# A decoder step on eight cores: the first norm by Ln and Exp with its squares on two engines, parameters loaded first, and the last state update moved behind the scaled rows

## The chip, the cores and the metric

The kernel runs on all 8 cores of one Trainium2 chip (two dies, cores 0 to 3 and 4 to 7). Each core runs the same program on its own data, and no core waits for another. The metric is the device time in microseconds of the slowest core. Engines are named TensorE (PE), VectorE (DVE), ScalarE (ACT), GpSimd (POOL) and SyncE (SP), which issues the loads.

## The reference, cut to what matters

One inference step of a two-layer decoder: an RWKV-7 time mixer and a Conformer convolution, each followed by a gated ConvFFN, with a root-mean-square norm before and after each part. The change touches two places of layer 0, its first norm and the end of the time mixer's scan:

```
def _rmsnorm(x, g):
    xf = x.astype(jnp.float32)
    y = xf * lax.rsqrt(jnp.mean(xf * xf, axis=-1, keepdims=True) + NORM_EPS)
    return (y * g.astype(jnp.float32)).astype(x.dtype)
...
    h = _rmsnorm(x, p['norm_gain'][i, 0])
...
        s = (s * w_t[:, :, None, :] + sa[..., None] * b_t[:, :, None, :]
             + v_t[..., None] * k_t[:, :, None, :])
        return s, jnp.einsum('bhij,bhj->bhi', s, r_t)
...
    y = ((y - mu) * lax.rsqrt(var + LNX_EPS)).reshape(B, T, C)
    y = y * lnx_w.astype(jnp.float32) + lnx_b.astype(jnp.float32)
    bonus = (jnp.sum(rh * kh * r_k.astype(jnp.float32), axis=-1, keepdims=True) * vh).reshape(B, T, C)
    out = ((y + bonus).astype(x.dtype) * g) @ wo
```

There are 1,024 channels, 16 heads of 64, 512 prompt tokens and 8 sample tokens per core.

## The kernel before

Everything is fp32. `x` lies with channels on the partitions: `xT` has 8 slices (kt = 0 to 7) of 128 channels by 522 token columns (`W1`), loaded in four pieces of two slices each. Each engine's program is written out by hand in one order, and the engines meet at semaphores.

The start. ScalarE squares the 8 slices into `sq` (L1032). TensorE multiplies each by a matrix of 1/1024 into the PSUM tile `norm`, two halves of 261 columns per slice (`halves`, L599; one such fp32 matmul shows as two records), so that every partition holds the mean square of every token. ScalarE takes the root of the two halves into `rrow` (L1036), VectorE the reciprocals (L1392). Then VectorE makes the normed rows `h`, two slices at a time: x times gain times `rrow` (L1398), the shift column (L1400), and the differences `xx` of neighbouring tokens (L1403). The gain lies in `par`, the table of parameters. TensorE's next tile is `lwa`, the first low-rank product: per slice it multiplies `h` by `wa1` and `xx` by `scaled`. `wa1` is the first half of weight piece `l0` (columns 0 to 1023), and `wa2`, used later by `lora2`, is the second. `scaled` is `wa1` times mixing parameters, made by GpSimd in two products (L1795) once `par` and `l0` have landed. Behind `lwa` TensorE runs the projections `k`, `v` and `r` without a dependence on anything but these rows and weights.

SP's queue issues the loads in a fixed order: the four pieces of x, `l0` (1,024 KB), `par` (384 KB), `k0` (1,024 KB), `con` (constants), `k1`, `k2`, the state, and the rest behind semaphores that say that a slot is free.

The end of the scan. The time mixer runs over 9 chunks q. In each, TensorE forms `Rm`, `SA` and the state's increment `S{q}` in PSUM banks, and VectorE updates the state `S` by it (`state(q)`: an addition, L1558, and a product with the decay at the chunk's end, L1560). For the three chunks whose rows the core keeps, VectorE also centers and gates the rows (`y_gate`, L1531), and once ScalarE has taken the norm's scale by Ln and Exp (L1183, L1185), `y_scale` multiplies by it (L1540) and adds the bonus into `yg` (L1543), in two halves of four slices each. TensorE's output projection (`down`, L879) waits for the first half of the last chunk's `yg` (`z_last` 1) and from its third piece on for the second. ScalarE rounds the first FFN weights (L1252) and VectorE takes the remainder (L1615) after both halves.

Of the kernel before, what the change touches and what calls it, by code (L numbers as in the profile page):

```python
# [175 lines left out]
def build(nc, a, out):  # L176
    with ExitStack() as ctx:
# [190 lines left out]
        def wide(name, m=slice(0, P)):  # L368
# [3 lines left out]
                 "full", "mean_set", "eps_set", "column_zero", "pads_zero", "scaled_ready", "x_sq", "norm_root", "h_done", "xx_done", "xk_done", "mixed", "vec_done", "hwa_ready", "hg_ready", "k_sq", "k_copied", "lora_done", "cum_ready",  # L372
# [90 lines left out]
        def _(eng):  # L463
            def load(dst, src, s):
                eng.dma_start(dst, src).then_inc(s, 16)  # L465
# [12 lines left out]
            weights(INDEX["l0"])  # L478
            load(par[:], a["par"], sm["par_in"])
            weights(INDEX["k0"])  # L480
            load(con[:], a["con"], sm["con_in"])
# [105 lines left out]
        def _(pe):  # L587
# [21 lines left out]
            for kt in range(KT):  # L609
                pe.wait_ge(sm["x_sq"], kt + 1)  # L610
                ins = halves("norm", mean[:], sq[:, kt, 0:W1], kt == 0, kt == KT - 1)
# [3 lines left out]
            need("l0")  # L615
# [29 lines left out]
            def lora2(n):  # L645

                begin(f"w{n}")
                begin(f"a{n}")
                pe.wait_ge(sm["hwa_ready"], 1)
                for j, name in enumerate((f"w{n}", f"a{n}")):  # L650
                    r = slice(LW * j, LW * j + LW)
                    full(halves(name, wa2[r, n * P:(n + 1) * P], hwa[r], True, True))
# [358 lines left out]
        def _(act):  # L1011
# [11 lines left out]
            def tables(name):  # L1023

                nc.scalar.preload_act_table_set(name)  # L1025

            tables("sqrt_and_others")
            act.wait_ge(sm["eps_set"], 3)
            for kt in range(KT):
                if kt % 2 == 0:  # L1030
                    act.wait_ge(xt_in[kt // 2], 16)
                f(sq[:, kt, 0:W1], xT[:, kt, 0:W1], ACT.Square).then_inc(sm["x_sq"], 1)  # L1032
            take("norm")
            for z in range(2):
                c = slice(HALF * z, HALF * z + HALF)
                f(rrow[:, c], ps[:, at("norm") + 512 * z:at("norm") + 512 * z + HALF], ACT.Sqrt, bias=eps(0)).then_inc(sm["norm_root"], 1)  # L1036
            act.wait_ge(sm["norm_root"], 2)
            act.sem_inc(freed[PLACE["norm"]], 1)

# [8 lines left out]
            def key_norms(n):  # L1048

                act.wait_ge(sm["norm_max"], n + 1)  # L1050
                f(rinv, rinv, ACT.Ln).then_inc(sm["norm_root"], 1)
                act.wait_ge(sm["norm_root"], 3 + n)
                f(rinv, rinv, ACT.Exp, scale=-0.5).then_inc(sm["norm_done"], 1)
# [318 lines left out]
        def _(dve):  # L1372
# [14 lines left out]

            dve.wait_ge(sm["par_in"], 16)
            for z in range(2):
                dve.wait_ge(sm["norm_root"], z + 1)  # L1390
                c = slice(HALF * z, HALF * z + HALF)
                seq(v.reciprocal(rrow[:, c], rrow[:, c]))  # L1392
            after()
# [197 lines left out]
            for q in range(STEPS):  # L1591
                copy(Rm, f"Rm{q}")
                if q - 1 in OWN:
                    y_gate(q - 1)
                copy(SA, f"SA{q}")
                if q < LAST:
                    masked(MkT, f"Mk{q + 1}", "strict")
                if q - 1 in OWN:
                    y_scale(q - 1)
                if q == LAST:  # L1600
                    y_gate(q)
                state(q)
                if q + 1 in OWN:
                    own_masks(q + 1)
                    bonus_rows(q + 1)
            y_scale(LAST)

# [152 lines left out]
        def _(pool):  # L1760
# [30 lines left out]
            pool.wait_ge(w_in[SLOT[INDEX["l0"]]], 16)  # L1791
# [166 lines left out]
```

## Time and profile before

| | before |
|---|---|
| median of 2 timed runs | 703.1 us (701.47 and 704.72) |
| profiled execution, its own time | 700.62 us |
| span of its slowest core (core 3) | 698.8 us |
| spans of all cores | 687.9 to 698.8 us |
| TensorE busy on core 3 | 642.1 us (92%) |
| VectorE, ScalarE, GpSimd busy | 368.9, 347.6, 45.1 us |
| DMA | 116.44 MB, mean 167 GB/s |

A row of the timeline gives the start in microseconds from the span's start, the length, the engine, the line, the operation with its output and inputs, how many instructions are merged in it, and in brackets how long the engine had been idle and what ended that. A chain row gives start, length and what the chain was doing. "PEclk" is the granted clock of TensorE, 1.00 being 2.4 GHz and 0.50 being 1.2 GHz. All rows are of core 3, the slowest, where nothing else is said.

### The profile page before, as it was taken

How to read it: one execution, taken by the hardware profiler on the slowest of the kernel's cores; microseconds unless marked ns; L12 is line 12 of the kernel's file. 1: busy time of each engine (PE TensorE's matmuls, PEld its weight loads, DVE VectorE, ACT ScalarE, POOL GpSimd, SP SyncE). 2: the span in 40 equal slices, each digit the busy share in tenths (PEclk: the TensorE clock that was granted, in tenths of full speed). 3: DMA queues.
4: the chain of work that ended last, by engine and by line, in shares of the span. 5: the costliest groups of instructions: out<-in, count | busy, mean ns of one | idle time of the engine just before them, and what ended most of it. 6: DMA issues, size and time to landing. Idle time of an engine off the chain costs nothing.

```text
span 698.8 us, 12816 instructions; the slowest of 8 cores (687.9 to 698.8 us)
## 1 busy us (share of the span) xinstructions
PE 642.1 (92%) x5332; PEld 463.8 (66%) x5332; DVE 368.9 (53%) x671; ACT 347.6 (50%) x704; POOL 45.1 (6%) x95
## 2 busy tenths in 40 slices
PE   4699999999995999998899999999897689999996
PEld 4587877888985888896356656544496435565662
DVE  0847766409912233444346575645299144657554
ACT  3127878510121555514157465558593525655653
POOL 4100000000010100012000000000084000000000
PEclk9999999999985899999888888898899588888899
DMA  8502221373176203100959999985720064997811
GB/s 247 191 0 69 69 76 35 105 222 141 74 151 175 102 18 123 64 4 5 329 208 300 347 331 347 352 298 188 263 101 15 0 240 153 335 323 272 319 42 31
DMA packets 40373, 116.44 MB, mean 167 GB/s; under 512 B 24847, under 2 KB 24975, under 8 KB 27653
## 3 DMA queue, kind: packets, MB, share of 16 engines
q1 hardware_dynamic: 39168, 115.09, 49.1%
q8 instruction: 42, 0.69, 0.4%
q10 hardware_dynamic: 1149, 0.55, 0.4%
q14 instruction: 14, 0.11, 0.1%
HBM read 111.67 MB, written 4.05 MB: 166 GB/s over the span
## 4 chain that ended last, share of the span: by engine, by line
PE 75%; DVE 13%; DMA 3%; SPq 3%; issue 2%; ACT 2%; DVEq 0%; ACTq 0%
PE ps L879 17%; PE ps L599 16%; PE ps L665 8%; PE ps L904 7%; PE ps L917 6%; PE ps L916 6%; PE ps L918 6%; DVE sb_arena L1737 4%; DVE sb_arena L1491 2%; DVE sb_arena L1489 2%; SPq L465 2%; PE ps L759 2%; PE ps L943 1%; PE ps L802 1%; PE ps L676 1%
## 5 line engine op out<-in xcount | busy, mean ns | idle before, releaser
L599 PE MATMUL ps<-sb_arena,sb_base 128*128 128x261 f32 x608 | 136.7, 390 | 5.9 <-DVE sb_arena L1400 5.9
L599 PEld LDWEIGHTS ps<-sb_arena,sb_base 128*128 128x128 f32 x608 | 107.7, 190 | 28.6 <-issue 11.9
L916 PE MATMUL ps<-sb_w_hi,sb_hT_hi 128*106 128x512 f32 x164 | 81.7, 498 | 0.0
L1615 DVE TENSOR_TENSOR sb_w_lo<-sb_arena,sb_w_hi 128x2048 fp32r<-128x2048 f32 x22 | 50.3, 2290 | 56.5 <-ACT sb_w_hi L1252 56.4
L917 PE MATMUL ps<-sb_w_lo,sb_hT_hi 128*106 128x512 f32 x164 | 70.0, 427 | 0.0
L918 PE MATMUL ps<-sb_w_hi,sb_hT_lo 128*106 128x512 f32 x164 | 69.9, 426 | 0.0
L1252 ACT ACTIVATE sb_w_hi<-sb_arena 128x2048 fp32r<-128x2048 f32 x22 | 42.0, 1913 | 44.0 <-PE ps L918 43.6
L1615 DVE TENSOR_TENSOR sb_w_lo<-sb_base,sb_w_hi 128x2048 fp32r<-128x2048 f32 x19 | 43.4, 2286 | 28.2 <-ACT sb_w_hi L1252 28.2
L879 PE MATMUL ps<-sb_arena 128*106 128x512 f32 x112 | 58.2, 670 | 0.0
L879 PE MATMUL ps<-sb_base,sb_arena 128*106 128x512 f32 x96 | 50.2, 678 | 3.2 <-ACT sb_arena L1364 3.2
L1688 DVE SCALAR_TENSOR_TENSOR sb_arena<-sb_arena,sb_par 128x106 f32<-128x106 f32 x176 | 44.0, 323 | 14.0 <-ACT sb_arena L1279 14.0
L1252 ACT ACTIVATE sb_w_hi<-sb_base 128x2048 fp32r<-128x2048 f32 x19 | 36.3, 1913 | 22.0 <-PE ps L918 22.0
L917 PEld LDWEIGHTS ps<-sb_w_lo,sb_hT_hi 128*106 128x106 f32 x164 | 31.6, 193 | 15.1 <-issue 6.9
L916 PEld LDWEIGHTS ps<-sb_w_hi,sb_hT_hi 128*106 128x106 f32 x164 | 31.6, 193 | 15.1 <-issue 6.9
L879 PEld LDWEIGHTS ps<-sb_arena 128*106 128x106 f32 x112 | 21.3, 192 | 27.3 <-issue 25.8
L904 PE MATMUL ps<-sb_arena 128*106 128x512 f32 x72 | 38.8, 693 | 0.1
L918 PEld LDWEIGHTS ps<-sb_w_hi,sb_hT_lo 128*106 128x106 f32 x164 | 31.4, 192 | 10.8
L879 PEld LDWEIGHTS ps<-sb_base,sb_arena 128*106 128x106 f32 x96 | 18.8, 197 | 29.8 <-issue 25.0
L1025 ACT ACT_TABLE_LOAD x28 | 35.9, 1283 | 2.0 <-PEq L1932 0.7
L1327 ACT ACTIVATE sb_arena<-sb_con,sb_par 128x128 f32<-128x128 f32 x124 | 36.6, 386 | 0.0
L665 PE MATMUL ps<-sb_early,sb_arena 64*64 64x64 f32 x992 | 32.7, 219 | 2.4 <-ACT sb_early L1154 1.4
L665 PEld LDWEIGHTS ps<-sb_early,sb_arena 64*64 64x64 f32 x992 | 30.6, 135 | 3.9 <-DVE sb_early L1513 2.1
(189 smaller groups left out, 921.8 us busy)
## 6 DMA issues: line engine op xcount, KB each, us to landing
sb_base<-w SPq DMA_DIRECT2D x51, 1024.0 KB, 10.2
sb_arena<-w SPq DMA_DIRECT2D x45, 1024.0 KB, 8.8
sb_arena<-rows SPq DMA_DIRECT2D x1, 2688.0 KB, 19.5
sb_arena<-xT SPq DMA_DIRECT2D x4, 522.0 KB, 8.8
inverse<-sb_arena SPq DMA_DIRECT2D x4, 384.0 KB, 5.6
products<-sb_early SPq DMA_DIRECT2D x32, 32.0 KB, 4.9
sb_arena<-products SPq DMA_DIRECT2D x2, 512.0 KB, 7.2
sb_early<-w SPq DMA_DIRECT2D x1, 1024.0 KB, 9.3
```

What stands on the lines that cost most here:

```text
L599: ins = pe.matmul(ps[m, o:o + HALF], lhs, rhs[:, HALF * z:HALF * z + HALF], start=start, stop=stop)
L665: ins = pe.matmul(o[e:e + HS], lhs[e:e + HS], rhs[e:e + HS], start=start, stop=stop)
L879: ins = pe.matmul(out_rows[:, 512 * z:512 * z + 512], lhs[:, k0 + i, :], w[:, i, 512 * z:512 * z + 512], start=k0 + i == 0, stop=k0 + i == ...
L904: ins = pe.matmul(up_bank(u), hT[:, x, :], w[:, k, :], start=x == 0, stop=x == KT - 1)
L916: pe.matmul(up_bank(u), hT_hi[:, x, :], hi[:, k, :], start=x == 0, stop=False)
L917: pe.matmul(up_bank(u), hT_hi[:, x, :], lo[:, k, :], start=False, stop=False)
L918: ins = pe.matmul(up_bank(u), hT_lo[:, x, :], hi[:, k, :], start=False, stop=x == KT - 1)
L1025: nc.scalar.preload_act_table_set(name)
L1252: f(w_hi[i][:], slot(INDEX[name]), ACT.Copy).then_inc(sm["hi_second" if i else "hi_first"], 1)
L1327: f(diag(i), ident, ACT.Copy, scale=pcol("dww", w * KT + k)).then_inc(sm["diag_ready"], 1)
L1615: v.tensor_tensor(w_lo[i][:], slot(INDEX[UPS[u][i]]), w_hi[i][:].bitcast(F32), ALU.subtract).then_inc(sm["lo_second" if i else "lo_first"], 1)
L1688: ins = v.scalar_tensor_tensor(c, raw[:, t, w:w + M], pcol("ffw", (l * FW + w) * 2 * FT + t), c, ALU.mult, ALU.add)
```

## The change

Six edits, in two places of the program.

1. The squares of the odd slices move to VectorE, as products of a slice with itself, with a semaphore of their own (`x_sq_odd`). TensorE still takes the slices in order 0 to 7.
2. The root and the two reciprocals are replaced: ScalarE takes Ln of the two halves out of PSUM (with the same eps as bias), then one Exp with scale -0.5 over all 522 columns of `rrow`. The table loaded first is now that of Ln and Exp.
3. `par` is issued directly behind x.
4. `l0` is issued in two halves, the first behind `par`, the second behind `k0`. GpSimd's products and TensorE's `lwa` wait for the first half, `lora2` for the second.
5. `state(LAST)` moves behind `y_scale(LAST)`.
6. The counts of `norm_root` that the key norms wait for follow from edit 2.

```
             for j in range(4):
                 load(xT[:, 2 * j:2 * j + 2, 0:W1], a["xT"][:, 2 * j:2 * j + 2], xt_in[j])
-            weights(INDEX["l0"])
+            first = INDEX["l0"]
             load(par[:], a["par"], sm["par_in"])
+            load(slot(first)[:, 0:KT * P], a["w"][first][:, 0:KT * P], sm["first_half_in"])
             weights(INDEX["k0"])
+            load(slot(first)[:, KT * P:PW], a["w"][first][:, KT * P:PW], w_in[SLOT[first]])
             load(con[:], a["con"], sm["con_in"])
...
             for kt in range(KT):
-                pe.wait_ge(sm["x_sq"], kt + 1)
+                pe.wait_ge(sm["x_sq_odd" if kt % 2 else "x_sq"], kt // 2 + 1)
                 ins = halves("norm", mean[:], sq[:, kt, 0:W1], kt == 0, kt == KT - 1)
             full(ins)
-            need("l0")
+            pe.wait_ge(sm["first_half_in"], 16)
...
                 begin(f"a{n}")
+                need("l0")
                 pe.wait_ge(sm["hwa_ready"], 1)
...
-            tables("sqrt_and_others")
+            tables("natural_log_exp_and_others")
             act.wait_ge(sm["eps_set"], 3)
-            for kt in range(KT):
-                if kt % 2 == 0:
-                    act.wait_ge(xt_in[kt // 2], 16)
+            for kt in range(0, KT, 2):
+                act.wait_ge(xt_in[kt // 2], 16)
                 f(sq[:, kt, 0:W1], xT[:, kt, 0:W1], ACT.Square).then_inc(sm["x_sq"], 1)
             take("norm")
             for z in range(2):
                 c = slice(HALF * z, HALF * z + HALF)
-                f(rrow[:, c], ps[:, at("norm") + 512 * z:at("norm") + 512 * z + HALF], ACT.Sqrt, bias=eps(0)).then_inc(sm["norm_root"], 1)
-            act.wait_ge(sm["norm_root"], 2)
+                f(rrow[:, c], ps[:, at("norm") + 512 * z:at("norm") + 512 * z + HALF], ACT.Ln, bias=eps(0)).then_inc(sm["norm_log"], 1)
+            act.wait_ge(sm["norm_log"], 2)
             act.sem_inc(freed[PLACE["norm"]], 1)
+            f(rrow, rrow, ACT.Exp, scale=-0.5).then_inc(sm["norm_root"], 1)
...
+            for kt in range(1, KT, 2):
+                dve.wait_ge(xt_in[kt // 2], 16)
+                v.tensor_tensor(sq[:, kt, 0:W1], xT[:, kt, 0:W1], xT[:, kt, 0:W1], ALU.mult).then_inc(sm["x_sq_odd"], 1)
             dve.wait_ge(sm["par_in"], 16)
-            for z in range(2):
-                dve.wait_ge(sm["norm_root"], z + 1)
-                c = slice(HALF * z, HALF * z + HALF)
-                seq(v.reciprocal(rrow[:, c], rrow[:, c]))
-            after()
+            dve.wait_ge(sm["norm_root"], 1)
...
                 if q == LAST:
                     y_gate(q)
-                state(q)
+                else:
+                    state(q)
...
             y_scale(LAST)
+            state(LAST)
...
-            pool.wait_ge(w_in[SLOT[INDEX["l0"]]], 16)
+            pool.wait_ge(sm["first_half_in"], 16)
```

SP's queue at the start of the program, before; `sb_base<-w` of 128x2048 is a weight piece, the first of them `l0`:

```order
L465 DMA sb_arena<-xT 128x2x522 x4
L465 DMA sb_base<-w 128x2048
L465 DMA sb_par<-par 128x768
L465 DMA sb_base<-w 128x2048
L465 DMA sb_con<-con 128x1099
L465 DMA sb_base<-w 128x2048 x2
L465 DMA sb_S<-state 128x512
```

And after:

```order
L465 DMA sb_arena<-xT 128x2x522 x4
L465 DMA sb_par<-par 128x768
L465 DMA sb_base<-w 128x1024
L465 DMA sb_base<-w 128x2048
L465 DMA sb_base<-w 128x1024
L465 DMA sb_con<-con 128x1099
L465 DMA sb_base<-w 128x2048 x2
L465 DMA sb_S<-state 128x512
```

`l0` has become two issues of 128x1024, one on each side of `k0`, and the parameters stand ahead of both.

ScalarE from its first instruction, before:

```order
L1025 ACT_TABLE_LOAD
L1032 ACTIVATE sb_arena<-sb_arena 128x522 x8
L1036 ACTIVATE sb_arena<-ps,sb_epsilon 128x261 x2
L1025 ACT_TABLE_LOAD
L1043 ACTIVATE sb_arena<-ps 64x522
```

And after:

```order
L1028 ACT_TABLE_LOAD
L1034 ACTIVATE sb_arena<-sb_arena 128x522 x4
L1038 ACTIVATE sb_arena<-ps,sb_epsilon 128x261 x2
L1041 ACTIVATE sb_arena<-sb_arena 128x522
L1028 ACT_TABLE_LOAD
L1046 ACTIVATE sb_arena<-ps 64x522
```

Four squares have gone, and one instruction over 522 columns has come in between the two that read PSUM and the second table load.

VectorE at the end of the scan, before; the first row is `y_gate(LAST)`, the rows on `sb_S` are the state's update, those on `sb_yg` the end of `y_scale`:

```order
L1531 TENSOR_TENSOR sb_early<-ps,sb_early 128x256 x2
L1558 TENSOR_TENSOR sb_S<-sb_S,ps 128x512
L1560 TENSOR_TENSOR sb_S<-sb_S,sb_pend 128x512
L1540 TENSOR_TENSOR sb_early<-sb_early 128x256
L1543 TENSOR_TENSOR sb_yg<-sb_early 128x4x64
L1540 TENSOR_TENSOR sb_early<-sb_early 128x256
L1543 TENSOR_TENSOR sb_yg<-sb_early 128x4x64
L1615 TENSOR_TENSOR sb_w_lo<-sb_arena,sb_w_hi 128x2048
```

And after, each line number higher by 2 or 4:

```order
L1533 TENSOR_TENSOR sb_early<-ps,sb_early 128x256 x2
L1542 TENSOR_TENSOR sb_early<-sb_early 128x256
L1545 TENSOR_TENSOR sb_yg<-sb_early 128x4x64
L1542 TENSOR_TENSOR sb_early<-sb_early 128x256
L1545 TENSOR_TENSOR sb_yg<-sb_early 128x4x64
L1560 TENSOR_TENSOR sb_S<-sb_S,ps 128x512
L1562 TENSOR_TENSOR sb_S<-sb_S,sb_pend 128x512
L1619 TENSOR_TENSOR sb_w_lo<-sb_arena,sb_w_hi 128x2048
```

The two state instructions have moved behind the four of `y_scale`; nothing else of VectorE's order there differs.

## Rows read from the trace of the kernel before

**Rows 1.** List of cores: span and mean granted clock.

```profile
core 3: 698.8 us, clock 0.898
```

**Rows 2.** The page, part 4: shares of the chain that ended last.

```profile
PE 75%; DVE 13%; DMA 3%; SPq 3%; issue 2%; ACT 2%; DVEq 0%; ACTq 0%
```

**Rows 3.** Chain of waits, core 3, its start.

```profile
0.74 7.24 DMA sb_arena<-xT
...
8.86 9.60 PE ps L599 x32
...
18.48 0.49 ACT sb_arena L1036
```

**Rows 4.** Timeline, core 3, ScalarE, GpSimd, VectorE and TensorE at the start.

```profile
12.80 1.17 ACT L1032 ACTIVATE sb_arena<-sb_arena 128x522 f32<-128x522 f32 x2 [0.22 <-DMA sb_arena<-xT]
17.73 2.04 POOL L1795 TENSOR_TENSOR sb_early<-sb_base,sb_par 128x512 f32<-128x512 f32 x2 [9.80 <-DMA sb_par<-par]
18.48 0.85 ACT L1036 ACTIVATE sb_arena<-ps,sb_epsilon 128x261 f32<-128x261 f32 x2 [4.51 <-PE ps L599]
19.07 3.44 DVE L1392 RECIPROCAL sb_arena<-sb_arena 128x261 f32<-128x261 f32 x2 [19.07 <-ACT sb_arena L1036]
...
24.32 2.08 PE L599 MATMUL ps<-sb_arena,sb_base 128*128 128x261 f32 x4 [5.88 <-DVE sb_arena L1400]
```

**Rows 5.** The same on core 7.

```profile
15.20 0.85 ACT L1036 ACTIVATE sb_arena<-ps,sb_epsilon 128x261 f32<-128x261 f32 x2 [1.60 <-PE ps L599]
...
17.02 3.44 DVE L1392 RECIPROCAL sb_arena<-sb_arena 128x261 f32<-128x261 f32 x2 [17.02 <-DMA sb_par<-par]
```

**Rows 6.** Stretches, TensorE: busy, PEclk, DMA share, GB/s; cores 3, 5, 1, 1.

```profile
24.30:27.30 3.00, 2.98 (x7) 0.52 0.84 304
...
22.00:29.00 7.00, 5.36 (x13) 0.54 0.74 269
...
18.00:20.00 2.00, 0.68 (x4) 1.00 0.99 336
20.00:22.00 2.00, 0.00 (x0) 0.67 1.01 325
```

**Rows 7.** Timeline, core 3: ScalarE behind `lwa`, key norms, one product.

```profile
40.17 0.60 ACT L1043 ACTIVATE sb_arena<-ps 64x522 f32<-64x522 f32 x1 [19.46 <-PE ps L599]
...
53.59 0.64 ACT L1051 ACTIVATE sb_arena<-sb_arena 128x522 f32<-128x522 f32 x1 [1.01 <-DVE sb_arena L1443]
...
54.26 0.64 ACT L1053 ACTIVATE sb_arena<-sb_arena 128x522 f32<-128x522 f32 x1
...
57.53 0.70 DVE L1462 TENSOR_TENSOR sb_arena<-sb_arena 128x522 f32<-128x522 f32 x1
```

**Rows 8.** DMA issues, core 3: KB, us to landing (issued at 4.17).

```profile
sb_par<-par SPq DMA_DIRECT2D x1, 384.0 KB, 13.5
```

**Rows 9.** Timeline, core 3, end of the scan.

```profile
324.60 2.30 PE L781 MATMUL ps<-sb_early,sb_con 128*128 128x256 f32 x8 [0.40 <-ACT sb_early L1169]
...
326.60 0.68 DVE L1558 TENSOR_TENSOR sb_S<-sb_S,ps 128x512 f32<-128x512 f32 x1
...
327.02 0.42 ACT L1185 ACTIVATE sb_early<-sb_early 128x256 f32<-128x256 f32 x1
...
328.22 0.42 DVE L1540 TENSOR_TENSOR sb_early<-sb_early 128x256 f32<-128x256 f32 x1 [0.21 <-DVE sb_S L1560]
...
329.20 14.99 PE L879 MATMUL ps<-sb_base,sb_yg 128*106 128x512 f32 x32 [2.30 <-issue]
...
329.98 1.91 ACT L1252 ACTIVATE sb_w_hi<-sb_arena 128x2048 fp32r<-128x2048 f32 x1 [0.43 <-issue]
```

**Rows 10.** Line L1770, core 3: ns min/median/max, first and last start.

```profile
L1770 POOL TENSOR_TENSOR sb_early<-sb_early,sb_arena x3: 1175/1186/1485, 228.6 to 300.9; 128x512 f32<-128x512 f32 x3
```

**Rows 11.** Stretches, TensorE, core 6 and then core 3.

```profile
35.00:50.00 15.00, 15.00 (x58) 0.82 0.01 1
...
35.00:50.00 15.00, 15.00 (x72) 1.00 0.01 1
```

More of the change, by code:

```diff
@@ L371, in build @@
         NAMES = ["x_in", "con_in", "par_in", "own_in", "state_in", "hist_in", "rows_in", "out_done",
-                 "full", "mean_set", "eps_set", "column_zero", "pads_zero", "scaled_ready", "x_sq", "norm_root", "h_done", "xx_done", "xk_done", "mixed", "vec_done", "hwa_ready", "hg_ready", "k_sq", "k_copied", "lora_done", "cum_ready",
+                 "full", "mean_set", "eps_set", "column_zero", "pads_zero", "scaled_ready", "x_sq", "x_sq_odd", "first_half_in", "norm_log", "norm_root", "h_done", "xx_done", "xk_done", "mixed", "vec_done", "hwa_ready", "hg_ready", "k_sq", "k_copied", "lora_done", "cum_ready",
                  "exp_done", "prep_done", "staged", "prod_out", "prod_dec_out", "prod_dec_in", "dec_done", "dec_out", "dec_in", "dec_zero", "tri_zero", "inv_vec",
@@ L1051, in key_norms @@
                 f(rinv, rinv, ACT.Ln).then_inc(sm["norm_root"], 1)
-                act.wait_ge(sm["norm_root"], 3 + n)
+                act.wait_ge(sm["norm_root"], 2 + n)
                 f(rinv, rinv, ACT.Exp, scale=-0.5).then_inc(sm["norm_done"], 1)
```

## The prediction

> **What bounds the kernel now.** I read four views, in this order. The list of cores says which core's time counts: core 3 ends last, at 698.8 us [rows 1], and is the one I follow; the others start alike, some with x landed sooner. The chain of waits says what its end hangs on: TensorE for 75% of the span, VectorE for 13%, DMA for 3% [rows 2]. A microsecond taken out of a TensorE wait on that chain therefore moves everything behind it. Two such waits are touched here.
>
> The first is at the start. On core 3 the chain goes from the landing of the first x slice (7.98 us) over one square on ScalarE to the norm matmuls, 32 records from 8.86 us in 9.60 us without a gap, then over a root of 0.49 us to VectorE [rows 3], and TensorE starts again at 24.32 us [rows 4]. The timeline has the pieces: ScalarE's two roots 18.48 to 19.33, VectorE's two reciprocals 19.07 to 22.51, rows `h` from 22.54 right behind them, TensorE idle 5.88 us [rows 4]. On core 7 the norm is done by 15.20, but VectorE waits until 17.02 for the parameters, and ends its reciprocals at 20.46 [rows 5].
>
> The second is at the end of the scan over chunks: TensorE waits for `yg` from 326.9 to 329.20 [rows 9]. Ahead of its first half VectorE does the last state update (L1558, L1560) and then the scaled rows (L1540, L1543).
>
> **Squares on two engines: nothing.** VectorE takes the four odd slices, a 128x522 product of 0.70 us each [rows 7]; ScalarE keeps four of 0.63 (x8 before) [rows 4]. The cover is TensorE itself: from the first square on its 32 records run without a gap, and the first one waits for slice 0, which stays on ScalarE. On the other cores the same holds, also where TensorE must stop for a late pair: it starts again with the pair's even slice, ScalarE's too. If that cover were gone, at most one square, 0.6 us, would be won. VectorE had nothing to do then.
>
> **Root and reciprocal become Ln and Exp.** Removed: two reciprocals, 3.44 us [rows 4]. The two Ln read the same PSUM halves with the same bias as the two roots, so I take their 0.85 us. Added: one Exp over 522 columns. The trace has the same pair in the key norms, where a Ln of 0.64 is followed by an Exp of 0.64, start to start 0.67, which holds the wait between them [rows 7]. Core 3: Ln 18.48 to 19.33, Exp 19.36 to 20.00, and 0.10 from ScalarE's end to VectorE's start, as from the first root's end at 18.97 [rows 3] to 19.07 [rows 4]. So `h` starts at 20.10, where it started at 22.54: **2.44 us**. Bounds: 2.0 if a Ln from PSUM costs half as much again as a root, 2.5 if the waits shrink. There are still two table loads; the second, 1.28 us, moves behind the Exp, and its cover is ScalarE's idle time until L1043 at 40.17, 19.46 us of it [rows 7], so it costs nothing.
>
> **Parameters first, `l0` in halves.** The queue on SP gets one more issue. The parameters (384 KB) go ahead of `l0`, and of `l0` only 512 KB ahead of `k0`. On core 3 the last x slice landed at 12.8 and the parameters, 1,408 KB further on, at 4.17 + 13.5 = 17.7 us [rows 4, 8]: 3.5 us per 1,000 KB. The parameters should then land near 14.1, the first half near 15.9, and GpSimd, whose two products take 2.04 us, has the scaled weights at 18.0 in place of 19.8. On core 3 TensorE needs them only with the first `h` pair, which takes as long as from 22.54 to 24.32 now, so at 20.10 + 1.78 = 21.9; there the move brings nothing, and hides behind the norm. On core 7 it matters: Ln at 15.20, Exp to 16.7, `h` at 16.8, 3.7 us sooner, against weights scaled at about 17.4 (its parameters landed 0.7 us sooner than core 3's) and needed at 16.8 + 1.78 = 18.5. With the old order the weights would be ready at 17.02 + 2.04 = 19.1 [rows 5], so there the new order is worth some 0.5 us. The second half of `l0` and `con` are needed only behind `hwa`, which ScalarE starts at 40.17 [rows 7], more than 20 us after their issue; that hides them and the extra issue.
>
> **A rule of the Trainium skill on that overlap.** On cores like 7 GpSimd's products would lie beside VectorE's first `h` rows, where until now they lay beside reciprocals. GpSimd's product L1770 took 1.49 us at 300.9, where a VectorE product of two SBUF operands (L1560) ran beside it, against 1.18 otherwise [rows 10]; one product of the scaled weights takes 1.02 [rows 4]. By the rows the overlap costs GpSimd 0.3 us, inside its 1.0 us of slack on core 7, and on core 3 the two don't meet (18.0 against 20.1), so it adds nothing to the sum. The Trainium skill, SBUF — State Buffer, section "Who interferes with whom", says that such a VectorE instruction and a GpSimd one that reads SBUF take a shared port in turn, each for its whole length, whoever comes first; by it VectorE could be the one to wait, and core 7 would then gain up to 1 us less.
>
> **Last state update behind the rows.** ScalarE's first Exp of that block ends at 327.02 + 0.42 = 327.44. VectorE is free at 326.60, when it starts the update, and without it could start L1540 0.11 us after ScalarE's end, at 327.55 in place of 328.22 [rows 9]: **0.67 us**, and TensorE, which needs only the first half of `yg`, starts at 328.53. Bounds: 0.5 (a later Exp sets it) to 0.7. The second half comes at 329.3 in place of 329.9, needed 7 us later. The update, 1.4 us (326.60 to 328.01), now runs from 329.3 to 330.7, under ScalarE's 1.91 us L1252, whose result L1615 waits for until 331.9. Behind it hang only the store of the state and SP's later loads, and ahead of that wait SP issues ten pieces more, the later ones gated by TensorE. TensorE writes other PSUM banks meanwhile, so the update's late reading of its bank stops nobody.
>
> **Sum.** 2.44 + 0.67 = 3.1 us off core 3; core 7 would get 3.7 + 0.67 = 4.4 by the same steps, so core 3 stays the one that counts. From the profiled execution's 700.62 us that gives 697.5. The two timed runs were 701.47 and 704.72, median 703.1; the same 3.1 off that gives 700.0. The profiled one is the lowest of three, so I put the forecast between, **699.0 us**.
>
> **Rivals.**
> *The clock gives more.* In its 5.88 us gap TensorE's granted clock fell from 2.4 to 1.2 GHz, and core 3 did its first 3.0 us of work at a mean of 0.52, a loss of 1.4 us; core 5 did 5.36 us at 0.54, a loss of 2.5 [rows 6]. The gap is now about 3.4 us. If the clock does not fall, core 3 gains 1.4 more: 697.6. If it falls just as work begins, the loss is like core 5's and 1.1 of the gain goes: 700.1. For: the gap is 2.4 us shorter. Against: on core 1 the norm ended at 18.68, and the mean of 0.67 over 20 to 22 puts the fall at 20.7, only 2.0 us later [rows 6]. Chance that it gives over 1 us more: 0.17.
> *The start's gain is hidden.* GpSimd's scaled weights, late behind the first half of `l0`, set TensorE's start on the slowest core. It decides from a landing after 19.8 us on core 3 (21.9 less 2.04), later than `l0` and the parameters (17.7) landed before [rows 8]. If it takes half the gain, 700.4; if the Ln/Exp pair did nothing at all and only the scan's end gained, 702.4. Chance 0.12.
> *Slower than before: a stretch at a reduced clock.* On core 6 TensorE ran from 35 to 50 us at 0.82, on core 3 the same work at 1.00 [rows 11]: 15 us times 0.18 is 2.7 us. TensorE is busy sooner and with less pause after the change. One such stretch more on the slowest core leaves 701.7, two give 704.4. It decides from 3.1 / 0.18 = 17 us more at that level. For: nothing in the schedule keeps it away, and core 6 shows it. Against: the work is the same, only 3 us earlier. Chance of ending above before: 0.08.
>
> **How the numbers follow.** The forecast case has 0.60, the clock's gift 0.17, the hidden gain 0.12, slower 0.08, the rest 0.03. The range takes the first three cases and the runs' own spread of 3 us: 695.5 to 702.5. Against 703.1, 2% is 14 us, which is about what a measurement of this kernel can tell from no change; no case reaches it, as the part of the start that the change can touch, from 18.5 to 24.3 us, is 6 us. So 0.02 faster, 0.96 within, 0.02 slower.
>
> **What the new profile would show.** Right: no reciprocal ahead of `h`; on the late cores Exp ends 1.5 us after the norm matmuls and `h` begins 0.1 us later; norm matmuls as long as before (9 to 10 us) although squares come from two engines; parameters landed by 15 us, GpSimd done before `h`'s first pair; at the scan's end L1540 right behind ScalarE's Exp, TensorE's idle 1.6 us in place of 2.3, the update beside L1252. Wrong: TensorE's first real matmul waiting for GpSimd; more than 1.78 us from the first `h` row to TensorE's start, beside GpSimd; the norm matmuls shorter; and a total that moved by other than 3 to 4 us while these steps hold, which would point to the clock rows.

## The result and the profile after

| | before | changed kernel |
|---|---|---|
| median | 700.5 us (19 runs) | 696.9 us (20 runs) |
| profiled execution, span of its slowest core | 698.8 (core 3) | 693.7 (core 2) |
| mean span of its eight cores | 693.6 | 688.1 |

The ratio is 0.9933, with a 95% interval of 0.9912 to 0.9954: 3.2 to 6.2 us faster, and no change by the 2% bound. The medians here and below are of all runs, while ratios and intervals leave out the slow ones, in which the cores of one die show a lower granted clock and a longer span. The forecast was 699.0 us in a range of 695.5 to 702.5, and 3.1 us off the time before by its steps. Before was now measured at 700.5, at the level of its profiled execution, 700.62, so the comparison to hold the forecast against is 700.5 to 696.9, and the sum made from the profiled execution, 697.5.

The list of cores, as [rows 1]; the other six lie at 684 to 693:

```profile
core 2: 693.7 us, clock 0.899
...
core 5: 680.5 us, clock 0.914
```

The page's chain of waits has the shares of [rows 2]; TensorE still bounds the kernel:

```profile
PE 75%; DVE 13%; DMA 3%; SPq 3%; ACT 2%; issue 2%; DVEq 0%; ACTq 0%
```

The start on core 2 in the timeline (start, length, engine, line, operation, and in brackets the idle time ahead and what ended it), to be read beside [rows 3, 4]. Lines 599, 1036, 1398, 1400 and 1795 of before are 601, 1038, 1400, 1402 and 1799 now; L1041 is the Exp, L1393 VectorE's squares.

```profile
8.04 0.70 DVE L1393 TENSOR_TENSOR sb_arena<-sb_arena 128x522 f32<-128x522 f32 x1 [8.04 <-DMA sb_arena<-xT]
...
8.89 9.72 PE L601 MATMUL ps<-sb_arena,sb_mean 128*128 128x261 f32 x32 [8.89 <-ACT sb_arena L1034]
...
15.62 2.04 POOL L1799 TENSOR_TENSOR sb_early<-sb_base,sb_par 128x512 f32<-128x512 f32 x2 [7.69 <-DMA sb_base<-w]
18.65 0.85 ACT L1038 ACTIVATE sb_arena<-ps,sb_epsilon 128x261 f32<-128x261 f32 x2 [5.24 <-PE ps L601]
19.61 0.64 ACT L1041 ACTIVATE sb_arena<-sb_arena 128x522 f32<-128x522 f32 x1
...
20.35 1.44 DVE L1400 SCALAR_TENSOR_TENSOR sb_arena<-sb_arena,sb_par 128x522 f32<-128x522 f32 x2 [6.87 <-ACT sb_arena L1041]
...
22.13 2.08 PE L601 MATMUL ps<-sb_arena,sb_base 128*128 128x261 f32 x4 [3.52 <-DVE sb_arena L1402]
```

Norm matmuls end at 18.61 (8.89 + 9.72), `h` begins at 20.35: 1.74 us. Before, on core 3, it was 18.46 to 22.54, 4.08. TensorE's pause is 3.52 in place of 5.88. That is the forecast, and so it stands on cores 0, 1, 2, 5 and 6. On core 7 it does not, as against [rows 5]:

```profile
16.15 0.64 ACT L1041 ACTIVATE sb_arena<-sb_arena 128x522 f32<-128x522 f32 x1
16.50 2.50 POOL L1799 TENSOR_TENSOR sb_early<-sb_base,sb_par 128x512 f32<-128x512 f32 x2 [8.57 <-DMA sb_base<-w]
...
16.87 2.68 DVE L1400 SCALAR_TENSOR_TENSOR sb_arena<-sb_arena,sb_par 128x522 f32<-128x522 f32 x2 [3.75 <-ACT sb_arena L1041]
...
19.90 2.08 PE L601 MATMUL ps<-sb_arena,sb_base 128*128 128x261 f32 x4 [4.76 <-DVE sb_arena L1402]
```

The same two rows of `h` take 2.68 us beside GpSimd's two products in place of 1.44 alone, so TensorE pauses 1.24 us longer. From the first `h` row to TensorE's start it is 3.03 us there, where the forecast had 1.78. On core 3 the pair took 2.04 and the pause was 4.11; on core 4 it was 1.53 and 3.60. On these two GpSimd's products took 2.04 us, as alone.

The end of the scan on core 2, beside [rows 9]: `y_scale`'s product (L1542, before L1540) now starts 0.09 us behind ScalarE's Exp, both halves of the update (L1560, L1562) come later, and the wait for L1255 is still there behind them. TensorE is idle 1.61 us in place of 2.30, on every core 1.61 or 1.62.

```profile
327.37 0.42 ACT L1188 ACTIVATE sb_early<-sb_early 128x256 f32<-128x256 f32 x1
...
327.88 0.42 DVE L1542 TENSOR_TENSOR sb_early<-sb_early 128x256 f32<-128x256 f32 x1 [0.85 <-ACT sb_early L1188]
...
329.50 0.68 DVE L1560 TENSOR_TENSOR sb_S<-sb_S,ps 128x512 f32<-128x512 f32 x1
...
329.90 1.91 ACT L1255 ACTIVATE sb_w_hi<-sb_arena 128x2048 fp32r<-128x2048 f32 x1
...
331.85 2.29 DVE L1619 TENSOR_TENSOR sb_w_lo<-sb_arena,sb_w_hi 128x2048 fp32r<-128x2048 f32 x1 [0.95 <-ACT sb_w_hi L1255]
```

**Where the profiled 5.1 us came from.** On the mean of the eight cores TensorE starts `lwa` at 22.94 us before and at 19.96 after, 2.98 us sooner (2.60 from the shorter pause, 0.38 since the norm ended sooner in this profile), and its pause at the scan's end is 0.68 shorter. Yet the row behind that pause (L879, now L882) starts at 328.61 before and at 325.91 after, only 2.70 us sooner: 1.0 us was lost between the two places, where the change touches nothing. The mean span is 5.5 us shorter, so half of it arises later, again where the change touches nothing. The chain of waits of the slowest core shows it (start, length, what). After, core 2:

```profile
550.44 17.01 PE ps L882 x32
...
583.01 3.99 PE ps L907 x8
...
626.35 3.62 PE ps L882 x8
...
647.37 3.71 PE ps L882 x8
657.69 3.43 PE ps L882 x8
667.68 3.43 PE ps L882 x8
679.12 8.60 PE ps L882 x20
```

Before, core 3:

```profile
553.18 16.61 PE ps L879 x32
585.82 4.20 PE ps L904 x8
...
651.46 4.20 PE ps L879 x8
...
672.79 3.43 PE ps L879 x8
684.22 8.60 PE ps L879 x20
```

At the first of these rows core 2 is 2.74 us ahead, at the row of 583.01 it is 2.81, at the last 5.10. The 2.3 us between are mostly three blocks of eight matmuls that take 3.43 to 3.71 us in place of 4.20. The 2.74 is no proof of the forecast's 3.1 either: core 2 started `lwa` 2.19 us ahead of core 3 before (22.13 against 24.32), was only 0.33 ahead at L882 (328.87 against 329.20), and won the rest between there and 550 us. The stretch from 570 to 690 us was granted a mean clock of 0.88 there and 0.85 on core 3 before; the first row is core 2 after, the second core 3 before (the stretch, its length, TensorE's busy time and instructions, the granted clock, the DMA share, GB/s):

```profile
570.00:690.00 120.00, 117.39 (x392) 0.88 0.63 217
...
570.00:690.00 120.00, 117.30 (x386) 0.85 0.61 221
```

So one pair of profiles tells of the change only by its local rows; its two spans also hold a draw of the clock as large as the change.

### The profile page after: what moved, and what is told of

It is laid out like the page before. It is cut to its first block, busy times and chain, and to the rows that moved or that the text cites. A ratio compares the mean times of both kernels' runs of the same rounds, so it can differ in the third digit from the quotient of the medians.

```text
span 693.7 us, 12824 instructions; the slowest of 8 cores (680.5 to 693.7 us)
## 1 busy us (share of the span) xinstructions
PE 641.6 (92%) x5332; PEld 465.3 (67%) x5332; DVE 368.3 (53%) x673; ACT 346.3 (50%) x701; POOL 45.2 (7%) x95
## 4 chain that ended last, share of the span: by engine, by line
PE 75%; DVE 13%; DMA 3%; SPq 3%; ACT 2%; issue 2%; DVEq 0%; ACTq 0%
PE ps L882 17%; PE ps L601 17%; PE ps L668 8%; PE ps L907 6%; PE ps L920 6%; PE ps L919 6%; PE ps L921 6%; DVE sb_arena L1741 5%; SPq L465 2%; DVE sb_arena L1493 2%; DVE sb_arena L1491 2%; PE ps L762 2%; PE ps L946 1%; PE ps L805 1%; PE ps L679 1%
## 5 line engine op out<-in xcount | busy, mean ns | idle before, releaser
L1255 ACT ACTIVATE sb_w_hi<-sb_arena 128x2048 fp32r<-128x2048 f32 x22 | 42.0, 1913 | 42.2 <-PE ps L921 37.6
L882 PE MATMUL ps<-sb_arena 128*106 128x512 f32 x112 | 57.7, 664 | 0.0
L882 PE MATMUL ps<-sb_base,sb_arena 128*106 128x512 f32 x96 | 49.3, 667 | 3.2 <-ACT sb_arena L1367 3.2
L1692 DVE SCALAR_TENSOR_TENSOR sb_arena<-sb_arena,sb_par 128x106 f32<-128x106 f32 x176 | 44.0, 323 | 14.1 <-ACT sb_arena L1282 14.1
L1255 ACT ACTIVATE sb_w_hi<-sb_base 128x2048 fp32r<-128x2048 f32 x19 | 36.4, 1917 | 21.0 <-PE ps L921 21.0
L882 PEld LDWEIGHTS ps<-sb_arena 128*106 128x106 f32 x112 | 21.1, 190 | 27.0 <-issue 25.4
L882 PEld LDWEIGHTS ps<-sb_base,sb_arena 128*106 128x106 f32 x96 | 18.4, 193 | 29.3 <-issue 24.5
L907 PE MATMUL ps<-sb_arena 128*106 128x512 f32 x72 | 37.8, 677 | 0.1
```

Source lines behind the costliest of these rows:

```text
L882: ins = pe.matmul(out_rows[:, 512 * z:512 * z + 512], lhs[:, k0 + i, :], w[:, i, 512 * z:512 * z + 512], start=k0 + i == 0, stop=k0 + i == ...
L907: ins = pe.matmul(up_bank(u), hT[:, x, :], w[:, k, :], start=x == 0, stop=x == KT - 1)
L1255: f(w_hi[i][:], slot(INDEX[name]), ACT.Copy).then_inc(sm["hi_second" if i else "hi_first"], 1)
L1692: ins = v.scalar_tensor_tensor(c, raw[:, t, w:w + M], pcol("ffw", (l * FW + w) * 2 * FT + t), c, ALU.mult, ALU.add)
```

## Experiments

Of each experiment only the main lines of its edit against the kernel named are shown. A run's "before" is the kernel before on the same chip. These chips ran it in 676 to 679 us at a granted clock near 0.95; the local rows were the same as above.

| run | median | before | ratio, 95% interval |
|---|---|---|---|
| e1 Ln and Exp alone | 676.19 | 678.79 | 0.9959 [0.9943, 0.9975] |
| e2 state update alone | 677.02 | 678.79 | 0.9977 [0.9952, 1.0002] |
| e3 order of loads alone | 679.28 | 678.79 | 0.9998 [0.9978, 1.0019] |
| e6 changed, matmuls in the pause | 672.38 | 676.6 | 0.9954 [0.9925, 0.9984] |
| e7 changed, matmuls ahead of the norm | 671.85 | 676.6 | 0.9937 [0.9916, 0.9957] |
| e8 changed kernel | 671.59 | 676.4 | 0.9944 [0.9918, 0.9971] |
| e9 both kinds of matmuls | 670.33 | 676.4 | 0.9921 [0.989, 0.9951] |
| e11 e9, loads held, finer first slice | 669.61 | 676.4 | 0.991 [0.9882, 0.9938] |

e1 to e3 share one measurement of before, e6 and e7 a later one on the same chip, and e8, e9 and e11 one on another chip. The mean span of all eight cores, over the same runs as the ratios, shows small changes better than the slowest core does, being known to about 1 us for a difference. By it e1 is 3.0 us below before, e2 1.7, e3 1.1 and e8 3.9; e9 is 2.0 us below e8, and e11 2.9.

My theory at this point: Ln and Exp give 2.4 us, the state update 0.7, the loads and the squares nothing of their own, and the load order serves to keep GpSimd's products away from `h`. The rival: the clock or the earlier transfers carry the gain.

**e1, Ln and Exp alone.**

```diff
-            tables("sqrt_and_others")
+            tables("natural_log_exp_and_others")
-                f(rrow[:, c], ps[...], ACT.Sqrt, bias=eps(0)).then_inc(sm["norm_root"], 1)
+                f(rrow[:, c], ps[...], ACT.Ln, bias=eps(0)).then_inc(sm["norm_log"], 1)
+            f(rrow, rrow, ACT.Exp, scale=-0.5).then_inc(sm["norm_root"], 1)
-                seq(v.reciprocal(rrow[:, c], rrow[:, c]))
```

> The kernel before with only the first norm changed: Ln of the two halves and one Exp in place of two roots and two reciprocals; squares, loads and state update as before. My theory (the norm's chain is the gain): on every core whose parameters have landed by then, VectorE's first h row starts 1.7 us after the norm matmuls end (before: 4.1), so TensorE's pause shrinks by 2.4 us; where the parameters land later than that (16.8 to 17.7 us), h starts at their landing. Total 2 to 3 us below before. Because GpSimd's two products still wait for the parameters, they now lie beside the first h rows on the early cores: h's first pair should take up to 1.2 us longer there, or TensorE waits for the scaled weights. Rival (the loads' order is the gain): less than half of the 3.6 us shows up here. Third theory (nothing but the clock): the pause shrinks but the total does not move.

2.8 us faster (1.7 to 3.9), so this edit carries most of the gain, and the rival (the loads' order) falls. Two cores (0 and 3) have the full effect, a pause of 3.52 us; on the other six it is 4.08 to 5.59, since there GpSimd waits for parameters that come behind all of `l0`, and meets `h`. Core 1 in the timeline:

```profile
17.86 3.10 DVE L1395 SCALAR_TENSOR_TENSOR sb_arena<-sb_arena,sb_par 128x522 f32<-128x522 f32 x2 [17.86 <-DMA sb_par<-par]
17.90 2.50 POOL L1792 TENSOR_TENSOR sb_early<-sb_base,sb_par 128x512 f32<-128x512 f32 x2 [9.98 <-DMA sb_par<-par]
...
21.31 1.21 PE L599 MATMUL ps<-sb_arena,sb_base 128*128 128x261 f32 x2 [5.59 <-DVE sb_arena L1397]
```

Both engines are released by one landing, 0.4 us later than the Exp alone would have released VectorE. VectorE's pair takes 3.10 us, 1.66 more than alone, GpSimd's 2.50, 0.46 more.

**e2, the state update alone.**

```diff
                 if q == LAST:
                     y_gate(q)
-                state(q)
+                else:
+                    state(q)
...
             y_scale(LAST)
+            state(LAST)
```

> The kernel before with only the last state update moved behind the scaled rows. My theory: TensorE's pause ahead of the output projection falls from 2.30 to 1.6 us on all cores, VectorE's update (1.4 us) hides beside ScalarE's rounding of the first FFN weights, total 0.7 us less, which is below what four rounds can tell. Rival: the second half or the FFN weights' rounding comes later and gives it back, then the pause is shorter but the time from the projection's start to the first FFN matmul is longer by the same 0.7.

TensorE's idle time ahead of L879 is 1.61 or 1.62 us on all eight cores, 0.68 less than before. The total, 1.6 us faster with an interval that reaches zero, agrees and can't prove it; by the mean of all cores it is 1.7, of which the rows account for 0.7, and the rest stays open. Nothing is given back behind it: on core 3 L1617 waits 0.94 us for ScalarE, as the forecast had it.

```profile
332.41 13.95 PE L879 MATMUL ps<-sb_base,sb_yg 128*106 128x512 f32 x32 [1.61 <-issue]
335.39 2.29 DVE L1617 TENSOR_TENSOR sb_w_lo<-sb_arena,sb_w_hi 128x2048 fp32r<-128x2048 f32 x1 [0.94 <-ACT sb_w_hi L1252]
```

**e3, the order of loads alone.**

```diff
-            weights(INDEX["l0"])
             load(par[:], a["par"], sm["par_in"])
+            load(slot(first)[:, 0:KT * P], a["w"][first][:, 0:KT * P], sm["first_half_in"])
             weights(INDEX["k0"])
+            load(slot(first)[:, KT * P:PW], a["w"][first][:, KT * P:PW], w_in[SLOT[first]])
```

> The kernel before with only the loads reordered (parameters first, l0 in halves). My theory: parameters land by 14 us, GpSimd starts between 14 and 17.5 us instead of 16.8 to 17.8; on late cores the norm's end still sets h, so nothing changes there; on early cores h starts 1 to 1.5 us sooner (the reciprocals start at the norm's end and not at the parameters' landing). Total 0 to 1 us less. Rival (loads are the gain): 2 us or more less.

No change in the time of the slowest core. The pause is 5.88 us (6.03 on core 4), where before it was 6.3 to 7.1 on the cores whose x is early. The reciprocals now start right behind the root on those cores too, and GpSimd's products lie beside them without harm to either, as on core 1:

```profile
14.64 2.04 POOL L1798 TENSOR_TENSOR sb_early<-sb_base,sb_par 128x512 f32<-128x512 f32 x2 [6.72 <-DMA sb_base<-w]
...
15.65 3.44 DVE L1395 RECIPROCAL sb_arena<-sb_arena 128x261 f32<-128x261 f32 x2 [15.65 <-ACT sb_arena L1039]
```

So an earlier landing does help the cores with x early, and the mean span falls by 1.1 us. The slowest core of the two main profiles (core 3 before, core 2 after) had x late.

**e4, the squares alone.**

```diff
-                pe.wait_ge(sm["x_sq"], kt + 1)
+                pe.wait_ge(sm["x_sq_odd" if kt % 2 else "x_sq"], kt // 2 + 1)
...
+            for kt in range(1, KT, 2):
+                dve.wait_ge(xt_in[kt // 2], 16)
+                v.tensor_tensor(sq[:, kt, 0:W1], xT[:, kt, 0:W1], xT[:, kt, 0:W1], ALU.mult).then_inc(sm["x_sq_odd"], 1)
```

> The kernel before with only the odd squares moved to VectorE. My theory: the norm matmuls take as long as before on every core (8.8 to 9.8 us where TensorE runs through), since TensorE is at 1.2 GHz for their first half and the even slice of a late pair sets its restart; nothing moves. Rival: the last pair's second square was late, and the norm ends 0.6 us sooner after the last x slice lands on cores where TensorE had paused for it.

One run, 676.66 us, within the runs of before. The norm matmuls take 8.71 to 10.31 us from first to last (before: 8.76 to 9.89), so they are not shorter; core 0 is shown below, without a gap. Where TensorE paused for the last pair (cores 3 and 7), it ended 2.03 us behind its restart, as on core 2 before, so the rival's 0.6 us is not there.

```profile
5.48 10.23 PE L599 MATMUL ps<-sb_arena,sb_mean 128*128 128x261 f32 x32 [5.48 <-ACT sb_arena L1031]
```

**e5, changed kernel with GpSimd's two 128x512 products in eight of 128x128.** It asks whether each instruction holds the other engine back for its length.

```diff
-                p.tensor_tensor(scaled[:, :, c], first[:, :, c], ...)
+                for g in range(4):
+                    ks = slice(KT // 4 * g, KT // 4 * (g + 1))
+                    p.tensor_tensor(scaled[:, ks, c], first[:, ks, c], ...)
```

> The changed kernel with GpSimd's two products of 128x512 cut into eight of 128x128. Theory (VectorE's first h row and GpSimd's product take turns, each for a whole instruction): where they meet, VectorE's first pair of h rows takes at most 1.43 plus one or two short GpSimd products, so under 2.3 us and never 2.7 us or more as on core 7 of the changed kernel, and GpSimd's own products are the ones that stretch. GpSimd as a whole takes about 3.2 us (eight of 0.4 us, from its 128x64 products of 0.3 us), so it may now set TensorE's start where the first half of l0 lands after 16.5 us. Rival (the long pair comes from a late landing or from the semaphore): cutting the products changes nothing in the pair's length.

VectorE's first pair was at most 1.71 us on any core, so its wait is bounded by the length of GpSimd's instruction. But GpSimd then lost: on core 5 its work, 2.04 us in two pieces alone, took 5.65, and TensorE waited for it. It did so on cores 1, 2 and 5 (pauses of 5.69 to 7.64); the rest had 3.5 to 3.8. The expected 3.2 us for GpSimd's work was too little where the two engines met. It has one run, 675.0 us.

```profile
16.94 1.58 DVE L1400 SCALAR_TENSOR_TENSOR sb_arena<-sb_arena,sb_par 128x522 f32<-128x522 f32 x2 [3.75 <-ACT sb_arena L1041]
17.10 5.65 POOL L1802 TENSOR_TENSOR sb_early<-sb_base,sb_par 128x128 f32<-128x128 f32 x8 [9.18 <-DMA sb_base<-w]
...
22.86 1.65 PE L601 MATMUL ps<-sb_arena,sb_base 128*128 128x261 f32 x3 [7.64 <-POOL sb_early L1802]
```

**e6, changed kernel with matmuls in the pause.** The result goes to a PSUM bank that is written afresh later.

```diff
+            for _ in range(7):
+                pe.matmul(ps[:, at("k0"):at("k0") + HALF], mean[:], sq[:, KT - 1, 0:HALF], start=True, stop=True)
             pe.wait_ge(sm["first_half_in"], 16)
```

> The changed kernel with seven matmuls of 128x261 added between the norm's and the first low-rank product's, into a PSUM tile that is overwritten later, so that TensorE rests about 0.5 us instead of 3.5 us there (seven take 3.0 us at the full clock). It costs nothing if they end before h arrives. Theory A (the pause lets the clock fall, and that cost 0 to 2.5 us of the work behind it): the first 10 us of work behind the pause run at a granted clock of 1.00 on all cores (0.71 to 1.00 in the changed kernel), and the total falls by 1 to 2 us. Theory B (the total is set by other stretches of reduced clock that follow the work done): the local clock is 1.00 and the total stays.

The first 10 us behind the start were granted 1.00 on seven cores (0.83 on core 6, where the pause was 1.95 us), against 0.71 to 0.86 on seven cores of the changed kernel. So the fall does follow TensorE's idleness there. From the norm's end to the start nothing moved. Core 5:

```profile
18.45 3.24 PE L618 MATMUL ps<-sb_arena,sb_mean 128*128 128x261 f32 x14
...
22.14 1.12 PE L601 MATMUL ps<-sb_arena,sb_base 128*128 128x261 f32 x4 [0.44 <-DVE sb_arena L1404]
```

The four matmuls take 1.12 us where core 2 above needed 2.08. Yet the ratio, 0.9954, is no better than that of the changed kernel itself on another chip (e8, 0.9944), as Theory B had it; the 1 to 2 us of Theory A don't show.

**e7, changed kernel with matmuls ahead of the norm.**

```diff
             pe.wait_ge(sm["mean_set"], 1)
+            for _ in range(22):
+                pe.matmul(ps[:, at("k0"):at("k0") + P], mean[:], mean[:], start=True, stop=True)
```

> The changed kernel with 22 matmuls of 128x128 put ahead of the norm's matmuls, from 1 us on, so that TensorE has its full clock when x lands. They take about 7 us (the first half at 1.2 GHz), so they end near 8 us, when the late cores' first slices land. Theory (the norm's 9 to 10 us are TensorE's, half of them at 1.2 GHz, and not the squares'): the norm matmuls end 1.8 us after the last pair's even square, near 15.2 us, on all cores, which is 3.4 us sooner on the late cores and nothing on the earliest; total 2 us less or so. GpSimd's scaled weights (16.1 to 19.6 us) are then what TensorE waits for on some cores, and VectorE meets GpSimd more often. Rival (landing of x or the squares set the norm's end): the end does not move.

The norm then takes 7.22 to 8.14 us in place of 8.88 to 10.53 (the changed kernel), and ends by 16.2 us on every core, where the latest of the changed kernel ended at 18.6; so on the late cores its length was TensorE's clock, and not the squares. `h` then meets GpSimd on four cores (1, 3, 5 and 6, pause 4.56 to 5.02). The ratio, 0.9937, doesn't show the expected 2 us beside e8. Core 5:

```profile
8.59 7.32 PE L601 MATMUL ps<-sb_arena,sb_mean 128*128 128x261 f32 x32
...
17.19 2.50 POOL L1801 TENSOR_TENSOR sb_early<-sb_base,sb_par 128x512 f32<-128x512 f32 x2 [9.27 <-DMA sb_base<-w]
17.64 2.61 DVE L1402 SCALAR_TENSOR_TENSOR sb_arena<-sb_arena,sb_par 128x522 f32<-128x522 f32 x2 [4.18 <-ACT sb_arena L1043]
```

**e8, the changed kernel again; e9, it with the edits of e6 and e7.**

> The changed kernel itself, beside the next ones on the same chip, for a common measure. Theory: 0.5 to 0.9% below before (0.9933 where it was first timed); VectorE's first h row 1.73 us after the norm's end on every core, TensorE's pause 3.5 us, or up to 1.3 us more where GpSimd's products lie beside the first h rows.

> The changed kernel with both sets of filler matmuls: 22 ahead of the norm, 7 in the pause. Theory A (the early clock is worth its local time): norm at the full clock and ending by 16.2 us on every core, the first 10 us of low-rank work at 1.00, total 3 to 4 us less than the changed kernel. Theory B (other reduced stretches follow the work done and take it back): the same picture up to 40 us and less than 1 us off the total.

e8 repeats the result on another chip: 0.9944. Its collisions are on cores 1, 4 and 7, with pauses up to 5.03 us, 1.5 more than 3.5 and not 1.3. In e9 TensorE starts at 18.5 to 20.9 us, at 1.00 on all cores, against 18.3 to 21.3 in e8, at 0.69 to 0.83 on six of them. By medians it is 1.3 us faster than e8, and the intervals overlap; by the mean of all cores it is 2.0, between its two theories.

**e10, changed kernel with later loads held back.** GpSimd's start varied from 14.05 to 17.52 us in the changed kernel. Are transfers issued later taking bandwidth from the first half of `l0`?

```diff
             load(slot(first)[:, 0:KT * P], a["w"][first][:, 0:KT * P], sm["first_half_in"])
+            eng.wait_ge(sm["first_half_in"], 16)
             weights(INDEX["k0"])
```

> The changed kernel with SP waiting for the first half of l0 before it issues k0 and the rest. Theory (k0 and what follows take bandwidth from what is needed first, and that is why the first half lands as late as 17.5 us on some cores): GpSimd starts by 15 us on every core and no h pair is stretched. Rival (each DMA engine works through its queue in order, so later issues don't hurt): the landings stay between 14 and 17.5 us. k0 then lands near 24 us, ahead of its use at 36, so the total does not suffer either way.

They are, by the one profile of this run: GpSimd starts by 15.25 us on all eight cores (from 13.85), and the pair of `h` takes 1.44 and the pause 3.51 or 3.52 everywhere. With the same wait in e11 the latest start is 15.71 us, and no `h` row meets GpSimd's products there either. The latest of e10, core 4:

```profile
15.25 2.04 POOL L1800 TENSOR_TENSOR sb_early<-sb_base,sb_par 128x512 f32<-128x512 f32 x2 [7.32 <-DMA sb_base<-w]
18.33 1.44 DVE L1401 SCALAR_TENSOR_TENSOR sb_arena<-sb_arena,sb_par 128x522 f32<-128x522 f32 x2 [4.72 <-ACT sb_arena L1042]
```

Its single time, 674.11 us, can't show whether that helps the slowest core.

**e11, all of them.** e9 with five matmuls in the pause, the wait of e10, and a semaphore of its own for the first slice of `h`, so that TensorE starts after one slice and not after two.

```diff
-                pe.wait_ge(sm["h_done"], kt // 2 + 1)
+                pe.wait_ge(*((sm["h_zero"], 1) if kt == 0 else (sm["h_done"], kt // 2 + 1)))
```

> All of it on the changed kernel: 22 fillers ahead of the norm, 5 in the pause, SP holding back k0, and TensorE starting on slice 0 of h alone (VectorE makes slice 0, its shift column and difference, then slice 1; TensorE's first wait is for slice 0). Theory: TensorE starts 0.9 us after the first h row begins instead of 1.8, so the pause is 2.6 us; together with the fillers 4 to 5 us less than the changed kernel, and 8 to 9 less than before. Rival: VectorE can't keep up (1.7 us a slice against TensorE's 1.76) and GpSimd's scaled weights, needed 0.9 us sooner, set the start: then less than 0.5 us more than with the fillers alone.

Core 0, the slowest:

```profile
14.91 2.04 POOL L1810 TENSOR_TENSOR sb_early<-sb_base,sb_par 128x512 f32<-128x512 f32 x2 [6.99 <-DMA sb_base<-w]
...
17.88 0.76 DVE L1404 SCALAR_TENSOR_TENSOR sb_arena<-sb_arena,sb_par 128x522 f32<-128x522 f32 x1 [4.61 <-ACT sb_arena L1046]
18.97 1.12 PE L602 MATMUL ps<-sb_arena,sb_base 128*128 128x261 f32 x4 [0.63 <-DVE sb_arena L1406]
```

TensorE starts at 17.97 to 19.32 us on every core, at 1.00, and 1.1 us behind the first `h` row, not 0.9. It is the fastest version, 6.1 us below before, where 8 to 9 were expected, and 2.0 below e8 by medians, where 4 to 5 were expected; its interval still overlaps that of e8. In the profiled runs the mean span of its eight cores is 4.0 us below that of e8 (660.4 against 664.4), the slowest core only 2.0. The lists of cores, e8 and then e11, show why:

```profile
core 4: 657.4 us, clock 0.958
...
core 7: 670.7 us, clock 0.939
```

```profile
core 0: 668.7 us, clock 0.944
core 1: 653.8 us, clock 0.959
```

Cores with the same work lie 13 to 15 us apart, and the longest have a lower clock than the shortest. The time is that of the worst draw of eight, which a microsecond at the start shifts, but does not decide.

## Why the forecast came out as it did

- **Squares: nothing.** Right: e4 has the norm at its old length.
- **Ln and Exp: 2.44 us.** Right. TensorE's pause on a late core was 5.88 and is 3.52, so 2.36; the Exp starts 0.11 us behind the second Ln and not 0.03. The Ln from PSUM costs 0.85, like the root. The second table load (20.27 on core 2) stops nobody.
- **State update: 0.67 us.** Right, 0.68, on all cores; e2 has nothing given back. The update runs beside L1255, for which VectorE still waits 0.95 us behind it.
- **Loads.** Alone nothing for the slowest core, as forecast, and 1.1 us for the mean span. "The new order is worth some 0.5 us" on core 7 was too little and too narrow: without it (e1) six cores have `h` beside GpSimd, and pause 0.6 to 2.1 us longer, a part of that for the later landing; with it three have, by 0.1 to 1.2 us.
- **The step that failed** is "By the rows the overlap costs GpSimd 0.3 us, inside its 1.0 us of slack on core 7, [...] so it adds nothing to the sum", and with it core 7's gain of 4.4 us. I had read from [rows 10] what GpSimd lost, and put what VectorE would lose, which stood on no row, at nothing in the sum. It lost 1.24 us on core 7, 0.60 on core 3 and up to 1.66 in e1. Core 7 paused 4.76 us, not 3.5, and TensorE started 2.37 us sooner there, not 3.7. The prediction had named this picture, more than 1.78 us from the first `h` row to TensorE's start, among its signs of being wrong. That the total still fell into the range is luck in part: the slowest core of this profile, core 2, had no such meeting. The Trainium skill, SBUF — State Buffer, section "Who interferes with whom", says that the engine which comes second waits out the other's whole instruction; by that rule core 7 would gain up to 1 us less, and the trace bears it out, with 1.24, somewhat more since both rows of the pair met a product. e5 bears out the other half: with GpSimd in pieces, VectorE's loss falls to at most 0.3 us, and GpSimd is the one to wait. e10 and e11 remove the meeting, and with it the loss on every core.
- **"The parameters should then land near 14.1, the first half near 15.9".** Right as a mean only, 15.7 for the half. It landed between 14.0 and 17.5 us, and e10 shows what was missing in the estimate: transfers issued later take part of the rate.
- **"Core 3 stays the one that counts"** failed too. Core 2 ended last; which core has x late differs from run to run. The gain held since Ln and Exp save about the same on every late core.
- **The clock's gift** (0.17, over 1 us more) did not come. The clock still fell on seven of eight cores: on 0, 2, 3 and 7 within the pause, and on 1, 4 and 6 only behind it, their pause being granted 1.00 and their first 10 us of work 0.83. Core 2 in the stretch from 22 to 28 us:

```profile
22.00:28.00 6.00, 5.87 (x15) 0.54 0.94 338
```

  Core 5 is the exception, at 1.00 and the shortest span. On the mean of the eight cores the first 10 us behind TensorE's start were granted 0.78 before and 0.82 after, 0.4 us of work. On the slowest cores it went the other way, 0.86 on core 3 before and 0.73 on core 2 after, a loss of 1.3 us, which is the rival's own case of a fall just as work begins (1.1). The other two rivals did not come. The clock of the last stage then made the profiled span 2.3 us shorter.
- **The times of the second rival** were added up wrongly. Half of the 2.44 us lost makes 700.2 from the forecast of 699.0, not 700.4, and all of it 701.4; the 702.4 was counted from 703.1. Neither moves the range.
- **The total.** The steps give 3.0 us on a late core, by measured sizes 2.36 + 0.68. The forecast's 3.1 lies just below the measured 3.2 to 6.2 us, whose middle, 4.7, is more. The forecast of 699.0 itself stood 4.1 us under the 703.1 it started from, but 1.0 of that was a choice between two levels of before and no step. e1 and e2 apart sum to 2.8 + 1.6 = 4.4 us. Early cores gain more than late ones, since they no longer wait for the parameters: on the mean of the eight cores the two pauses shrank by 2.60 + 0.68 = 3.3 us, and the mean span of e8 fell by 3.9, known to about 1 us. There the steps suffice. Whether the some 1.6 us more on the slowest core is real or a draw of the clock, these runs can't settle: no run kept the clock alike on both sides.

## What to carry over

When a step between two engines is shortened, look at what a third engine does at the new time: here GpSimd's products had lain beside work that they don't disturb, and then lay beside work that they do. Price a collision for both engines, and move the cheap one away (an earlier landing, or later loads held back) rather than cut it up. Where the time is that of the slowest of eight cores, read the effect of a small change from local rows and from the mean span of all cores, since one core's end can move by more with the clock alone.

## What the runs showed of the hardware

- VectorE's reciprocal (one input) lay beside GpSimd's 128x512 products at no cost: 3.44 us and 2.04 us, as alone. Two rows of `h`, with two inputs from SBUF, did not: their 1.44 us became 2.68 and 3.10, and GpSimd's 2.04 became 2.50 (3.07 on core 7 of e8). Where they met only at the end of GpSimd's work (core 3, 2.04 for the pair), VectorE alone lost.
- A transfer that is issued first can land later for those issued behind it: the first half of `l0` at 14.0 to 17.5 us without a hold, at 13.9 to 15.7 with one (e10, e11).
- Matmuls whose result nobody reads raised the clock of the work behind them: the norm from 8.9 to 10.5 us down to 7.2 to 8.1, and the first four matmuls of `lwa` from 2.08 us to 1.12. Both kinds together took 2.0 us off the mean span of all cores (e9 against e8), and 1.3 off the median of the slowest.
